# Prompt attention with queries and keys split into high and low halves: scores as three products

## What was changed

Queries and keys are stored as a high half (`qhi`, `khi`, of type `F32R`, written by ACT's copy) and a low half (`qlo`, `klo`, what the high half leaves, by a subtraction on DVE). A score tile is the sum of three products in place of one product of full operands. The rope product stays in PSUM, in place in bank 7, and ACT's copy then takes all 128 rows of a query piece. `low_piece` on DVE subtracts the high half from bank 7, and only then may PE write the next piece there. The rotary key rows are loaded once into `yb`'s space (`kr`), and ACT and DVE make their high and low halves for both buffers before the first scores. DVE also waits there for the stores of the input projection's latent rows (`rows_stored`), which the longer buffers may overlap.

```diff
-        qT, kT = sb("qT", [P, 2, TP]), sb("kT", [P, 2, TP])
+        qhi, qlo = sb("qhi", [P, 2, TP], F32R), sb("qlo", [P, 2, TP], F32R)
+        khi, klo = sb("khi", [P, 2, TP], F32R), sb("klo", [P, 2, TP], F32R)
...
-            for u in range(2):
-                for row in (HD, QD):
-                    sp.dma_start(kT[row:row + ROPE, u, :], lat[:ROPE, 3, :TP]).then_inc(kr_in.h, 16)
+            for row in (HD, QD):
+                sp.dma_start(kr[row:row + ROPE], lat[:ROPE, 3, :TP]).then_inc(kr_in.h, 16)
...
             def piece(h, u, j):
                 if not (known(h, 1) and j == 0):
-                    pe.wait_ge(pc_copied.h, pc_copied.at(h * NPC + j))
-                if j == 1 or j == 2:
-                    pe.wait_ge(roped.h, roped.at(h * 2 + j))
+                    pe.wait_ge(pc_low.h, pc_low.at(h * NPC + j))
...
-                for c in range(0, n, 512):
-                    w = min(512, n - c)
-                    last = nc.tensor.matmul(ps[:, 2 * (i % 2) + c // 512, :w], qT[:, u, i * P:(i + 1) * P], kT[:, u, c:c + w],
-                                            start=True, stop=True)
+                for m, (q, k) in enumerate(split3(qhi, qlo, khi, klo)):
+                    for c in range(0, n, 512):
+                        w = min(512, n - c)
+                        last = nc.tensor.matmul(ps[:, 2 * (i % 2) + c // 512, :w], q[:, u, i * P:(i + 1) * P], k[:, u, c:c + w],
+                                                start=(m == 0), stop=(m == 2))
...
             def copy_piece(h, u, j):
-                act.wait_ge(pc_done.h, pc_done.at(h * NPC + j + 1))
+                if j < 2:
+                    act.wait_ge(roped.h, roped.at(h * 2 + j + 1))
+                else:
+                    act.wait_ge(pc_done.h, pc_done.at(h * NPC + j + 1))
...
-                nc.scalar.activation(out[:HD, u, c], ps[:HD, 7, :], ACT.Copy).then_inc(pc_copied.h, 1)
+                out, n = (qhi, P) if j < 2 else (khi, HD)
+                nc.scalar.activation(out[:n, u, c], ps[:n, 7, :], ACT.Copy).then_inc(pc_copied.h, 1)
...
+            act.wait_ge(kr_in.h, kr_in.at(32))
+            for u in range(2):
+                last = nc.scalar.activation(khi[HD:, u, :], kr[HD:], ACT.Copy)
+            last.then_inc(kr_split.h, 1)
...
-                nc.vector.tensor_tensor(qT[HD:, u, c], ps[HD:, 7, :], tabs[HD:, c], ALU.mult).then_inc(roped.h, 1)
+                nc.vector.tensor_tensor(ps[HD:, 7, :], ps[HD:, 7, :], tabs[HD:, c], ALU.mult).then_inc(roped.h, 1)
+
+            def low_piece(h, u, j):
+                dve.wait_ge(pc_copied.h, pc_copied.at(h * NPC + j + 1))
+                c = slice((j % 2) * 512, (j % 2) * 512 + 512)
+                high, low, n = (qhi, qlo, P) if j < 2 else (khi, klo, HD)
+                nc.vector.tensor_tensor(low[:n, u, c], ps[:n, 7, :], high[:n, u, c].bitcast(F32), ALU.subtract).then_inc(pc_low.h, 1)
...
+            dve.wait_ge(kr_split.h, kr_split.at(1))
+            for u in range(2):
+                last = nc.vector.tensor_tensor(klo[HD:, u, :], kr[HD:], khi[HD:, u, :].bitcast(F32), ALU.subtract)
+            last.then_inc(kr_split.h, 1)
+            before.rows_stored(dve)
```

More of the change, by code:

```diff
@@ L2041, in last_stores, with rows_stored @@
             store(sp, 1, NPAIR - 1)
+        def rows_stored(self, eng):
+            for s in range(2):
+                eng.wait_ge(nrm_out[s].h, nrm_out[s].at(32 * (5 - s)))
         def values(self, pe):
@@ L2133, in mla_prompt @@
         yb = sb("yb", [P, 2, NTP, HD])
+        kr = yb[:].rearrange("p u i v -> p (u i v)")
         ps = ctx.enter_context(nc.psum_tensor("ps_mp", [P, 8, 512], F32))
@@ L2137, in mla_prompt @@
         pc_done, pc_copied, roped = sem("piece_done"), sem("piece_copied"), sem("roped")
+        pc_low, kr_split = Later(S.ffn.c12_made, 0), Later(S.ffn.c21_made, 0)
         s_done, nm_made, p_made = sem("s_done"), sem("nm_made"), sem("p_made")
@@ L2196, in scores @@
                 if i == 0:
-                    pe.wait_ge(pc_copied.h, pc_copied.at(h * NPC + NPC))
-                    pe.wait_ge(roped.h, roped.at(h * 2 + 2))
+                    pe.wait_ge(pc_low.h, pc_low.at(h * NPC + NPC))
                 if not known(G, 2):
@@ L2245, in _ @@
             pe.wait_ge(v_dve.h, v_dve.at(NTP // 2))
-            pe.wait_ge(kr_in.h, kr_in.at(64))
+            pe.wait_ge(kr_split.h, kr_split.at(2))
             scores(0, 0, 0)
@@ L2273, in copy_piece @@
                     act.wait_ge(s_done.h, s_done.at((h - 1) * NTP))
-                out = qT if j < 2 else kT
-                nc.scalar.activation(out[:HD, u, c], ps[:HD, 7, :], ACT.Copy).then_inc(pc_copied.h, 1)
+                out, n = (qhi, P) if j < 2 else (khi, HD)
+                nc.scalar.activation(out[:n, u, c], ps[:n, 7, :], ACT.Copy).then_inc(pc_copied.h, 1)
             def exps(h, i):
@@ L2303, in body @@
                 for i in range(NTP):
-                    if has_next and i < NPC:
-                        copy_piece(h + 1, 1 - u, i)
                     if i >= 4:
@@ L2311, in body @@
                         exps(h + 1, 0)
+                    if has_next and i < NPC:
+                        copy_piece(h + 1, 1 - u, i)
             heads(act, body)
@@ L2320, in rope @@
                 dve.wait_ge(pc_done.h, pc_done.at(h * NPC + j + 1))
-                if j == 0 and not known(h, 2):
-                    dve.wait_ge(s_done.h, s_done.at((h - 1) * NTP))
                 c = slice(j * 512, j * 512 + 512)
-                nc.vector.tensor_tensor(qT[HD:, u, c], ps[HD:, 7, :], tabs[HD:, c], ALU.mult).then_inc(roped.h, 1)
+                nc.vector.tensor_tensor(ps[HD:, 7, :], ps[HD:, 7, :], tabs[HD:, c], ALU.mult).then_inc(roped.h, 1)
[4 more added lines that the diff above has]
+                nc.vector.tensor_tensor(low[:n, u, c], ps[:n, 7, :], high[:n, u, c].bitcast(F32), ALU.subtract).then_inc(pc_low.h, 1)
             def maxima(h, i):
@@ L2360, in _ @@
                     rope(0, 0, t // 2)
+                low_piece(0, 0, t // 2)
+            dve.wait_ge(kr_split.h, kr_split.at(1))
[3 more added lines that the diff above has]
+            before.rows_stored(dve)
             maxima(0, 0)
@@ L2376, in body @@
                         out(h - 1, 1 - u, NTP - 1)
+                    if has_next and i < NPC:
+                        low_piece(h + 1, 1 - u, i)
             per = 2 * NTP + NTP
@@ L2405, in outputs_read @@
             pe.wait_ge(y_made.h, y_made.at(H * NTP))
+    S.ffn.c12_made.close(H * NPC)
+    S.ffn.c21_made.close(2)
     End.used = used
```

## What the kernel has to compute

```python
q = jnp.einsum('bsc,chd->bshd', _rmsnorm(c_q, q_norm_g), w_uq)      # 8 heads, 64 + 32 columns
q_nope, q_rope = q[..., :MLA_NOPE], q[..., MLA_NOPE:]
ckv = _rmsnorm(c_kv, kv_norm_g)
q_rope, k_rope = _rope(q_rope, ...), _rope(k_rope, ...)
...
s = _mla_scores(q_i, qr_i, ckv_f, kr_f)
s = jnp.where((qpos[:, None] >= kpos[None, :])[None, None], s, NEG)
p = jax.nn.softmax(s, axis=-1)
return jnp.einsum('bhqk,bkr->bqhr', p, ckv_f)
```

## Baseline

| | |
|---|---|
| runs | 2469.77 us median of 3 (2467.65 to 2485.14) |
| profiled execution | 2476.81 us, its span 2475.1 us |
| PE busy | 2383.8 us (96%) |
| PE weight loads busy | 2111.2 us (85%) |
| DVE busy | 1570.7 us (63%) |
| ACT busy | 1012.4 us (41%) |
| POOL busy | 430.9 us (17%) |
| mean granted TensorE clock | 0.984 of full speed |

### Its profile

How to read it: one execution, slowest core, us unless ns; L and a number is a source line. 1 busy time by engine, 2 the same in 40 slices (tenths; PEclk the granted TensorE clock), 3 DMA queues, 4 the chain that set the end, 5 groups by cost and what they waited for, 6 DMA issues and landing times.

```text
span 2475.1 us, 52876 instructions
## 1 busy us (share of the span) xinstructions
PE 2383.8 (96%) x21174; PEld 2111.2 (85%) x21174; DVE 1570.7 (63%) x2730; ACT 1012.4 (41%) x1786; POOL 430.9 (17%) x421
## 2 busy tenths in 40 slices
PE   7999999999999999999999999999799999999997
PEld 7999999988877799666656988877799999998886
DVE  6777766565684747767633444453777776666568
ACT  5333333353534747433332333341633333335343
POOL 4222100000051212000000122342522210000005
PEclk8999999999999999999999999999899999999999
DMA  4455523386545444422113012243455552338653
GB/s 158 162 200 175 198 79 113 119 317 226 172 143 163 130 119 126 122 64 62 33 47 127 26 59 74 77 160 123 144 179 200 169 199 75 108 130 317 216 172 117
DMA packets 306656, 346.58 MB, mean 140 GB/s; under 512 B 39633, under 2 KB 206370, under 8 KB 304882
## 3 DMA queue, kind: packets, MB, share of 16 engines
q1 hardware_dynamic: 252946, 286.85, 35.8%
q10 hardware_dynamic: 52256, 53.62, 6.3%
q0 software_dynamic: 1216, 2.80, 0.4%
HBM read 244.25 MB, written 98.41 MB: 138 GB/s over the span
## 4 chain that ended last, share of the span: by engine, by line
PE 79%; DVE 9%; issue 5%; ACT 4%; DMA 1%; POOL 1%; SPq 1%; ACTq 0%; POOLq 0%; DVEq 0%
PE ps_b L631 17%; PE ps_a L631 17%; PE ps_a L644 6%; PE ps_b L644 6%; PE ps_rk L3016 6%; PE ps_pj L1488 4%; PE ps_wo L3811 4%; PE ps_mp L2204 2%; PE ps_mp L2230 2%; PE ps_pj L1470 1%; PE ps_mp L2218 1%; PE ps_rk L3106 1%; PE ps_mp L2189 1%; PE ps_rk L3012 1%; PE ps_b L684 1%
## 5 line engine op out<-in xcount | busy, mean ns | idle before, releaser
L631 PE MATMUL ps_a<-X_a,W_a 128*128 128x272 f32 x3696 | 466.9, 289 | 6.0 <-DVE X_a L918 3.0
L631 PEld LDWEIGHTS ps_a<-X_a,W_a 128*128 128x128 f32 x3696 | 465.0, 189 | 7.9 <-DVE G_a L975 4.6
L631 PE MATMUL ps_b<-X_b,W_b 128*128 128x272 f32 x3696 | 466.9, 289 | 4.8 <-DVE X_b L918 2.8
L631 PEld LDWEIGHTS ps_b<-X_b,W_b 128*128 128x128 f32 x3696 | 465.0, 189 | 6.8 <-DVE G_b L975 3.8
L644 PE MATMUL ps_a<-W_a,H_a 128*128 128x512 f32 x924 | 214.8, 389 | 1.0 <-DVE H_a L1004 1.0
L644 PE MATMUL ps_b<-W_b,H_b 128*128 128x512 f32 x924 | 214.8, 389 | 1.0 <-DVE H_b L1004 1.0
L644 PEld LDWEIGHTS ps_a<-W_a,H_a 128*128 128x128 f32 x924 | 173.3, 188 | 37.4 <-DVE W_a L957 1.4
L644 PEld LDWEIGHTS ps_b<-W_b,H_b 128*128 128x128 f32 x924 | 173.3, 188 | 37.4 <-DVE W_b L957 1.4
L729 ACT ACTIVATE W_a<-wraw_a 128x512 fp32r<-128x512 f32 x154 | 95.8, 629 | 166.2 <-PE ps_a L631 65.5
L729 ACT ACTIVATE W_b<-wraw_b 128x512 fp32r<-128x512 f32 x154 | 95.8, 629 | 163.3 <-PE ps_b L631 65.1
L957 DVE TENSOR_TENSOR W_b<-wraw_b,W_b 128x512 fp32r<-128x512 f32 x154 | 113.6, 743 | 69.2 <-ACT W_b L729 69.2
(11 more groups left out here) (495 smaller groups left out, 4311.9 us busy)
## 6 DMA issues: line engine op xcount, KB each, us to landing
hraw_a<-hidden SPq DMA_DIRECT2D x77, 256.0 KB, 3.6
hraw_b<-hidden SPq DMA_DIRECT2D x77, 256.0 KB, 3.6
wraw_pj<-in_w_in SPq DMA_DIRECT2D x28, 512.0 KB, 3.9
wraw_a<-in_ffa_w_gate SPq DMA_DIRECT2D x22, 512.0 KB, 4.7
wraw_a<-in_ffa_w_up SPq DMA_DIRECT2D x22, 512.0 KB, 4.9
hraw_a<-in_ffa_w_down SPq DMA_DIRECT2D x22, 512.0 KB, 5.7
down_sums<-hraw_a SPq DMA_DIRECT2D x11, 1024.0 KB, 6.4
wraw_a<-down_sums SPq DMA_DIRECT2D x44, 256.0 KB, 2.9
```

The costliest lines, as they stand in the source:

```text
L631: last = nc.tensor.matmul(ps[:, bank + p, :PIECE], W[:, n % WC, wp, k * P:(k + 1) * P], operand(i, xp)[:, k, p * PIECE:(p + 1) * PIECE], s ...
```

## A guess before measuring

It took PE's waits for rope product, copy and subtraction, serial on one bank and late in their queues, as decisive, not occupancy. Terms 5.5+2+14.9+2.5-1.0 = 23.9 us on the 2469.8 median gave 2493.5, range 2479 to 2507.

## On the chip

About level: a run takes 0.43% more time than it did.

Over 20 runs of each, the changed kernel takes 2484.18 us (2477.99 to 2486.83) and the one before 2472.93 (2465.35 to 2485.14): a ratio of 1.0043, interval 1.0033 to 1.0052, so 8 to 13 us more. That is within the 1% that was forecast as "same", on its slower side; the predicted 2493.5 is 9 us too high, inside the range. The loss itself, 11 us, is half of the 23.9 us that the sum gave; a later part takes that apart. The profiled execution took 2481.0 us, its span is 2479.3.

What follows compares the result with a forecast made beforehand.

Steps and rivals of the forecast that it cites:

- start, up to piece 0 of head 1, at full clock: Start of the prompt attention: chained pieces of head 0, then rotary key halves, delay the first scores by 5.5 us.
- clock behind the gap: After PE stands over 5 us at the stage's start, the lower clock costs 0 to 3.4 us, taken as +2.
- heads, from that piece 0 to that of head 7: Heads each about +2.4 us, paid six times, once with 0.5 more: 14.9 us.
- from there to the end of the stage: Last head's pieces add 2.5 us; head 7, making no pieces, saves up to 1.0 by cheaper scores.
- Piece 0 to 1: In each head, the second piece waits for the output, then the subtraction: 5.16 us, not 4.26, +0.90.
- 1 to 2: In each head, rope product, probabilities' copy, output and subtraction delay the third piece: 4.48 us, not 3.11, +1.37.
- 2 to 3: In each head, maxima, exponentials, copy and subtraction delay the fourth piece: 3.45 us, not 3.01, +0.44.
- last two steps: In each head, from the fourth piece to turn 5, -0.20 us; from there to the next head's first piece, -0.12.
- What follows the stage waits for its end and moves whole: Everything after the prompt attention shifts by that stage's delay, with no change in its own length.
- PE remains the bound: Rival: extra DVE and ACT steps hide behind PE; only start and clock are paid, about 2472 us; chance 0.07.
- The clock falls in the heads: Rival: PE's waits after pieces 0 to 2 lower the clock once a head, 12 us in all, 2505; chance 0.12.
- products cost the old passes: Rival: three score products of two passes each take 22.9 us a head, 15 more, over 2590; chance 0.01.

Runs made afterwards that it cites:

- third trace: The kernel before the change, run a third time for its trace alone; its stage took 225.81 us.
- early split: The changed kernel with the rotary key rows split between head 0's pieces, not behind the last of them; 2474.19 us, ratio 1.0015 to the kernel before.
- with one product: The changed kernel with one score product (high by high) in place of three, copies, subtractions and waits kept; 2474.40 us, ratio 1.0014 to the kernel before.
- plain form: The changed kernel with scores as one plain 32-bit product of the high halves, low halves made but unused; 2494.64 us, ratio 1.0099 to the kernel before.

## Review

### Why the prediction was right, point by point

**The mechanism** was as written: PE waits before pieces 1, 2 and 3 for the subtraction, turn 5 and the next piece 0 come a little earlier, products cost 0.11 to 0.23 us, and the start is 5.7 later. The terms of its sum against the traces (the stage before from its third trace, which has no fall of the clock):

| term | predicted | measured |
|---|---|---|
| start, up to piece 0 of head 1, at full clock | +5.5 | +5.4 |
| clock behind the gap | +2 | +2.2 |
| heads, from that piece 0 to that of head 7 | +14.9 | +9.1 |
| from there to the end of the stage | +1.5 | +0.3 |
| behind the stage | 0 | -6 to -8 |

The first row is 6.09 less the part of the clock's price ahead of that piece, 0.66; the third is 10.61 less 1.54, both parts by the early split. The stage's four terms add up to 17.0. In the fourth row the two parts of the forecast, +2.5 and -1.0, came out as +2.1 and -1.8.

**The heads were mis-sized**, by up to a hundred-odd nanoseconds in several places. Piece 0 to 1: the output took 0.40 from its start to the subtraction, not 0.5; the subtraction 0.68, not 0.72; PE started 0.06 behind its end (1089.34 and 0.68 to 1090.08), not 0.15: +0.64, not +0.90. Shorter subtractions and hand-overs make 1 to 2 +1.24 (+1.37); with them, and a copy that started 0.68 behind the exponentials and not 0.78, 2 to 3 is +0.24 (+0.44). With the products at 6.6 a head and not 6.9, the last two steps gave back 0.69, not 0.32. The prediction named hand-overs as its weakest numbers and priced them at 6 us; they were all off to one side.

**Luck in the number.** The sum gave a loss of 23.9 us and the runs lost 11: the heads and the end of the stage are 7 too high in it, and the 6 behind the stage were not in it. The time came within 9 us, and not 13, because the sum stood on 2469.8, the median of 3 runs, where 20 runs have 2472.93. That the loss stays within 1% was given 0.52, with the middle of the walk just under that line; it came out with room to spare because both errors had made the forecast too high.

**"What follows the stage waits for its end and moves whole" failed.** The stretch up to the end of the recurrence got 6.5 us shorter on the mean of the traces, which is most of why the run lost 11 and not 17. PE's waits for code moved to other places in the program and shrank, and the clock fell for less time behind them; what had changed ahead of them was the code of the prompt stage. That the shift of the code makes the difference is argued, and that part stays open.

**The rivals.** "PE remains the bound" fell: taking away 4.4 us of PE's work gave 1.3. "The clock falls in the heads" did not come true with three products, and came in two heads with one. The ground given against it, 63% of busy time against the 39% ahead of the fall in the earlier trace rows, doesn't bear that weight, so that the clock stayed up was in part luck: with one product it fell behind 4 us in which PE was busy for 3.05, 76%. That products cost the old passes is refuted by the plain form at 0.7 a head more.

DVE is busy for 42.0 of 56 us after and 36.3 of 51 before. The Trainium skill ("Perfetto Trace Analysis", Identifying the Most-Contended Engine) would have the engine with the highest occupancy optimized first, and with weight loads at 38.6 that is DVE. By that rule, as the prediction put it, a head would be up to 2.8 us longer; it is 1.43 longer. The runs don't bear the rule out here: with all of DVE's work kept, two moves in the queues and a wider spacing took a head from 27.9 to 25.7 us, below the 26.5 of before.

### What to carry to other kernels

A step that is inserted between a producer and the reader that frees its buffer is priced by where it stands in its queue, not by its length: walk the queues, and expect that moving one step alone only moves the wait (0.1 us each here, 1.4 together). If a chain on one buffer is longer than the work between two uses of it, space the uses out before shortening the chain. And measure the stages that were not edited, too: here they hid over a third of the loss.

### What the runs showed of the hardware that was not expected

- DVE and PE hand over in 0.05 to 0.06 us here, from the recorded end of a subtraction to the start of the piece that waits for it, in heads 1 to 7 of both traces of the changed kernel.
- Products of reduced-precision operands follow one another by 0.11 us at 128 columns and 0.12 at 256 (1112.88 to 1113.00): narrow ones had no higher floor than the 127 ns of the feed-forward's 272 columns.
- PE stood for 1.5 to 2.8 us at fixed places of the recurrence; each wait of over 1 us that no instruction ended came to its end 2.17 to 2.51 us after the start of a 16 KB packet of the queue `q8 instruction`. With the edit in an earlier stage these waits moved and went from 9.9 to 14.4 us down to 7.1 to 7.4.
- The clock fell inside heads behind 4 us in which PE was busy for 3.05 (one product), and not behind 4 us with 2.77 (three products).
